# Moving the first four levels of a triangular inverse from TensorE to 16x16 blocks on VectorE, in a gated DeltaNet layer on eight cores

## The chip, the cores and the metric

One Trainium2 chip, all 8 cores. Each core runs the same program on its own window of tokens and writes 64 of the 512 output tokens; the cores exchange nothing. The metric is the device time in microseconds of the slowest core. Engines are called by the profile's names: PE (TensorE matmuls; PEld its weight loads), DVE (VectorE), ACT (ScalarE), POOL (GpSimd) and SP (SyncE, which issues every DMA here).

## What is computed

One layer of a gated DeltaNet followed by a SwiGLU block. For each of 16 heads the mixer needs, per chunk of tokens, the inverse of a unit lower triangular matrix (the kernel takes chunks of 128 tokens):

```
L = jnp.where(strict, jnp.einsum('bnhid,bnhjd->bnhij', k_beta, kc) * decay, 0.0)
sol = lax.linalg.triangular_solve(L + eye, rhs, left_side=True, lower=True, unit_diagonal=True)
...
def step(S, xs):
    ...
    v_new = u_i - jnp.einsum('bhcd,bhde->bhce', w_i, S)
    ...
    S = S * jnp.exp(g_last)[..., None, None] + jnp.einsum('bhcd,bhce->bhde', k_dec, v_new)
```

Before it stand an RMS norm, one projection to q, k, v, z and gates, a causal convolution of four taps and SiLU; after it a gated norm, the output projection, and the feed-forward block (1024 to 2816 to 1024). All is float32.

## The kernel before, in words

The 16 heads are worked off in eight groups of two (`delta_rule(g)`, once per engine). Every engine's program is written out by hand in a fixed order, engines meet only at semaphores, and an engine runs its program strictly in order.

**The inverse.** For each head `a` of the group and each of four chunks `t`, `amat` holds the 128x128 unit triangular matrix. It is inverted by doubling the block size seven times (`LEVELS = 1..7`). Each level is one half step per head, 14 half steps in all (`half0` to `half13`). In a half step PE forms four products for the next level (L928), DVE multiplies them with a table into `pmat` (L1605), PE applies `pmat` to `yr` (L935), and ACT copies the result back to `yr` (L1274). Half step n needs the `pmat` and the copied `yr` of half step n-2. A group begins with eight transposes of `amat` (L905).

**The fill.** Between those steps PE projects the keys and values of the next group: 24 pieces `project_kv` of three matmuls each (L694), one per half step and ten in the windows that follow the half steps. A tile is eight pieces; DVE brings a finished tile from its PSUM bank to `raw` (`evac_kv`, L1419), and from the third group on all these tiles use one bank, so the first piece of a tile waits for the evacuation of the tile before it.

**The chain of the group before.** The recurrence of group g-1 runs beside the half steps of group g, as hops: `z` and `s` (PE, then an ACT or DVE step), and `k`, which on PE waits for the state (`s_done`) that DVE has made from the `s` hop (L1543, L1545); DVE then forms `rbuf` from it (L1532). Before, `s0` stands in half1 and `k1` in half2, and so on, one hop to a half step.

**The windows.** After the half steps follow a residual correction (`xmat`, products L962, `fmat` L1622, product L980, `yfin`), the turning of the values, the key products of the next group and, on DVE, the making of the next `amat` (L1496, L1504).

**Other work.** DVE convolves keys and values (L1464 for the first tap, L1467 for the others). POOL splits the raw weights into `whi` and `wlo` (L655, L657) and masks the decay rows `dcmat` (L511), which ACT exponentiates (L1204). SP loads weights and, per group, the 512 KB of decay rows. Ahead of group 0 stand the norm, the gates, the q projection and the keys and values of group 0; the z projection (L729) fills group 0. Behind group 7 stand the output projection and the feed-forward block (L1076, L1097), whose 35 MB of weights are loaded as buffers come free.

Of the kernel before, what the change touches and what calls it, by code (L numbers as in the profile page):

```python
# [47 lines left out]
RING = 4  # L48
RAW_RING = 4
# [4 lines left out]
LEVELS = (1, 2, 3, 4, 5, 6, 7)  # L54
NL = len(LEVELS)

IDENT, INCL, UNSEEN, PAIR = range(4)
LEVEL0 = 4
GATE_COLS = 2 * HEADS
NCONST = LEVEL0 + NL  # L60
# [13 lines left out]
ORDER = [f"half{n}" for n in range(HALVES)] + [f"window{n}" for n in range(5)]  # L74
FILL_FIRST = dict(zip(ORDER, [2] + [3] * 13 + [2, 2, 2, 4, 99]))
FILL = dict(zip(ORDER, [1] * 14 + [2, 0, 2, 3, 99]))
FILL_LAST = dict(zip(ORDER, [1, 0] * NL + [0, 0, 1, 0, 0]))

# [6 lines left out]

def fill_items(g):
    key = [("kv", (g + 1, 0), k) for k in range(KD)]
    values = [("kv", (g + 1, u), k) for u in range(1, TILES_GROUP) for k in range(KD)]
    if g == 0:
        turns = [("qt", c, 0) for c in range(2)]  # L90
        return turns + key + [("z", n, k) for n in range(NZ) for k in range(KD)] + values
    if g < GROUPS - 1:
        return key + values
    return [("out", 0, h) for h in range(sum(FILL_LAST.values()))]


def stream_order():

    tiles = [("kv", (0, 0)), ("kv", (0, 1)), ("q", 0), ("kv", (0, 2)), ("q", 1)]
# [9 lines left out]
TWO_BANKS = STREAM.index(("kv", (2, 0)))  # L109
# [11 lines left out]
def items_before(g, step):  # L121

    plan = FILL_FIRST if g == 0 else FILL_LAST if g == GROUPS - 1 else FILL
    return min(sum(plan[name] for name in ORDER[:ORDER.index(step) + 1]), len(fill_items(g)))


def tile_ends(g):
# [7 lines left out]
HOPS = [("z", 0), ("s", 0), ("k", 1), ("z", 1), ("s", 1), ("k", 2), ("z", 2), ("s", 2), ("k", 3), ("z", 3), ("o", 3),  # L135
        ("turn", 3)]
HOP_HALF = dict(zip(HOPS[:-1], list(range(10)) + [HALVES - 1]))
DECAY_HALF = 6
DECAY_TILES = 2
TAP_HALVES = (3, 4, 5, 6, 8, 9)  # L140
SILU_HALF = 9
SILU_HALF_LAST = 7
# [11 lines left out]
def shape_constants():  # L154
# [4 lines left out]
            eye - ((col == row + 1) & (row % 2 == 0)).astype(np.float32)]  # L159
# [7 lines left out]
def build(nc, x_tiles, x_own, columns, ba_cols, kv_tiles, wide_tiles, out_tiles, ffn_tiles, down_tiles, fin_w, consts, out, decay_rows):  # L167
    with ExitStack() as ctx:
# [75 lines left out]
        split_at = place[0]  # L244
        whi = [sb(f"whi{s}", [P, HALF, P], F32R) for s in range(RING)]
        wlo = [sb(f"wlo{s}", [P, HALF, P], F32R) for s in range(RING)]
# [269 lines left out]
        def _(sp):  # L516
# [71 lines left out]
            for g in range(4, GROUPS):  # L588
                load_kv(g)
# [1170 lines left out]
```

## Time and profile before

| | us |
|---|---|
| median of 3 runs | 484.29 (483.8 to 486.48) |
| the profiled execution, its own time | 483.5 |
| its span, slowest core | 481.7 |
| up to the start of group 0's first transposes | 54.2 |
| groups 0 to 6 | 54.2 to 363.1 |
| group 7 and the end of the output projection | 363.1 to 414.6 |
| feed-forward block and output | 414.6 to 481.7 |
| busy: PE, DVE, ACT, POOL | 461.3, 308.2, 267.2, 143.5 |

The span runs from the first to the last instruction of the slowest core; the execution's own time is 1.8 us more. Times in a trace are counted from the start of the span. A matmul's row runs until its result is out, so rows of successive matmuls overlap; what one costs PE is read from start to start.

### The profile page before, as it was taken

To read this page: it belongs to the slowest core of one execution; us is meant where nothing else is said; L and a number is where in the kernel's file an instruction comes from. 1 tells how busy PE (TensorE), PEld (TensorE's weight loads), DVE (VectorE), ACT (ScalarE), POOL (GpSimd) and SP (SyncE) were. 2 spreads that over 40 slices of the span, in tenths; PEclk is the share of its full clock that TensorE was granted. 3 is DMA by queue.
4 is the path that set the end of the run, shared out by engine and by line. 5 is a ranking of instruction groups with operands and counts; after the bars stand their busy time and mean duration, and the time that the engine had idled before them with its cause. 6 is when DMAs were issued, how large, how long until landed. Compare 5 with 4: busy or idle time off the path is not lost.

```text
span 481.7 us, 7816 instructions; the slowest of 8 cores (477.9 to 481.7 us)
## 1 busy us (share of the span) xinstructions
PE 461.3 (96%) x2887; PEld 346.5 (72%) x2887; DVE 308.2 (64%) x630; ACT 267.2 (55%) x663; POOL 143.5 (30%) x139
## 2 busy tenths in 40 slices
PE   1999999999999999999999999999999999999996
PEld 1666676688888888898898888888887775233432
DVE  2965769367959895885988589599857753100000
ACT  4626338942695488369459746945875662121111
POOL 1443006342831651393156237316300200000000
PEclk9999999999999999999999999999999999999999
DMA  7984992995301211120121111001507959999980
GB/s 205 362 293 134 348 327 76 315 331 224 110 2 44 86 47 45 44 88 6 40 64 69 46 44 46 1 0 45 175 1 232 310 201 316 336 337 333 352 312 22
DMA packets 10485, 76.71 MB, mean 159 GB/s; under 512 B 1168, under 2 KB 1616, under 8 KB 6992
## 3 DMA queue, kind: packets, MB, share of 16 engines
q1 hardware_dynamic: 10448, 76.22, 47.2%
q8 instruction: 23, 0.38, 0.3%
q14 instruction: 14, 0.11, 0.1%
HBM read 75.92 MB, written 0.29 MB: 158 GB/s over the span
## 4 chain that ended last, share of the span: by engine, by line
PE 78%; ACT 5%; DMA 4%; DVE 3%; issue 1%; POOL 0%; DVEq 0%; ACTq 0%
PE bank L694 23%; PE bank L935 10%; PE bank L1076 8%; PE bank L928 7%; PE bank L1097 4%; DMA dcmat<-decay_rows 4%; PE bank L744 3%; PE bank L962 3%; PE bank L853 2%; PE bank L706 2%; PE bank L860 2%; ACT yr L1274 2%; PE bank L832 2%; PE bank L948 2%; PE bank L756 1%; PE bank L971 1%
## 5 line engine op out<-in xcount | busy, mean ns | idle before, releaser
L1274 ACT CAST yr<-bank 128x512 fp32r<-128x512 f32 (+1 forms) x224 | 107.0, 534 | 78.8 <-PE bank L935 78.7
L694 PE MATMUL bank<-h_hi,wlo 128*128 128x512 f32 x192 | 86.7, 452 | 10.0 <-DVE wlo L1388 8.4
L1605 DVE TENSOR_TENSOR pmat<-bank,cst 128x512 fp32r<-128x512 f32 x112 | 76.1, 681 | 6.0 <-PE bank L905 3.2
L935 PE MATMUL bank<-yr,pmat 128*128 128x256 f32 (+1 forms) x448 | 74.9, 290 | 2.1 <-ACT yr L1274 0.7
L694 PE MATMUL bank<-h_hi,whi 128*128 128x512 f32 x192 | 76.8, 400 | 0.0
L694 PE MATMUL bank<-h_lo,whi 128*128 128x512 f32 x192 | 76.3, 397 | 0.0
L655 POOL CAST whi<-wraw 128x512 fp32r<-128x512 f32 x47 | 35.6, 757 | 116.5 <-PE bank L694 94.1
L928 PEld LDWEIGHTS bank<-pmat,yr 128*128 128x128 f32 x384 | 54.4, 190 | 20.0 <-DVE pmat L1605 8.7
L935 PEld LDWEIGHTS bank<-yr,pmat 128*128 128x128 f32 x448 | 59.9, 191 | 8.6 <-issue 6.0
L657 POOL TENSOR_TENSOR wlo<-wraw,whi 128x512 fp32r<-128x512 f32 x47 | 64.9, 1382 | 3.8
L928 PE MATMUL bank<-pmat,yr 128*128 128x128 f32 x384 | 56.9, 270 | 1.0 <-ACT yr L1274 0.6
L1467 DVE SCALAR_TENSOR_TENSOR va<-raw,cols,va 128x512 f32<-128x512 f32 x48 | 50.8, 1058 | 0.0
L694 PEld LDWEIGHTS bank<-h_hi,wlo 128*128 128x128 f32 x192 | 37.1, 193 | 17.5 <-DVE h_lo L1383 11.4
L694 PEld LDWEIGHTS bank<-h_hi,whi 128*128 128x128 f32 x192 | 36.8, 191 | 8.5
L694 PEld LDWEIGHTS bank<-h_lo,whi 128*128 128x128 f32 x192 | 37.1, 193 | 4.0 <-issue 0.2
L1419 DVE TENSOR_TENSOR raw<-bank,rs_row 128x512 f32<-128x512 f32 x24 | 16.5, 688 | 30.4 <-PE bank L694 29.2
L639 POOL TENSOR_TENSOR kdec<-ktok,cd 128x512 f32<-128x512 f32 x16 | 20.4, 1297 | 38.4 <-PE bank L860 38.4
L1694 DVE TENSOR_TENSOR acts<-bank,sg 128x256 f32<-128x256 f32 (+1 forms) x6 | 2.4, 402 | 44.5 <-ACT sg L1359 44.5
L1622 DVE SCALAR_TENSOR_TENSOR fmat<-bank,cst 128x512 fp32r<-128x512 f32 x16 | 11.0, 690 | 25.2 <-PE bank L962 25.2
L508 POOL COPY qhat<-dcmat 128x128 f32<-128x128 f32 x7 | 2.0, 290 | 79.3 <-DMA dcmat<-decay_rows 79.3
L1317 ACT ACTIVATE vn<-bank,nk 128x128 f32<-128x128 f32 x60 | 16.4, 383 | 12.8 <-PE bank L971 12.8
L1467 DVE SCALAR_TENSOR_TENSOR kf<-raw,cols,kf 128x512 f32<-128x512 f32 x24 | 23.2, 965 | 0.1
(216 smaller groups left out, 746.5 us busy)
## 6 DMA issues: line engine op xcount, KB each, us to landing
big<-in_wide_tiles SPq DMA_DIRECT2D x6, 2048.0 KB, 18.1
wraw<-in_kv_tiles SPq DMA_DIRECT2D x23, 512.0 KB, 3.7
late<-in_ffn_tiles SPq DMA_DIRECT2D x5, 2048.0 KB, 14.3
big<-in_out_tiles SPq DMA_DIRECT2D x4, 2048.0 KB, 19.3
big<-in_ffn_tiles SPq DMA_DIRECT2D x4, 2048.0 KB, 16.7
late<-in_down_tiles SPq DMA_DIRECT2D x3, 2048.0 KB, 20.4
dcmat<-decay_rows SPq DMA_DIRECT2D x8, 512.0 KB, 3.8
last<-in_ffn_tiles SPq DMA_DIRECT2D x2, 2048.0 KB, 17.9
```

Source lines behind the costliest of these rows:

```text
L639: nc.gpsimd.tensor_tensor(kdec[:, a, :, :], ktok[:, :, :], per_token(cd[:, g, a, :]), ALU.mult).then_inc(kdec_done, 1)
L655: nc.gpsimd.tensor_copy(whi[slot][:, :, :], src).then_inc(hi_ready, 1)
L657: nc.gpsimd.tensor_tensor(wlo[slot][:, :, :], src, whi[slot][:, :, :].bitcast(F32), ALU.subtract).then_inc(lo_ready, 1)
L694: mm = nc.tensor.matmul(bank[stream_bank(st)][:, :], w[m % RING][:, k % HALF, :], r[:, k, :], start=(k == 0 and j == 0), stop=(k == KD - 1 ...
L928: mm = nc.tensor.matmul(b4[a][:, t, :], yr[:, a, t, 1, :], pmat[:, a, t, :], start=True, stop=True)
L935: mm = nc.tensor.matmul(dst, pmat[:, a, t, :], src, start=True, stop=True)
L1076: mm = nc.tensor.matmul(bank[c % 3][j * OWN:(j + 1) * OWN, 0:width], h2[:, k % HALF, k // HALF, :], slot[:, k, cols], start=(n == 0), stop ...
L1097: mm = nc.tensor.matmul(bank[Y_BANK][hf * OWN:(hf + 1) * OWN, :], acts[:, k0 + k, :], by_rows(slot)[:, k, hf * COLS:(hf + 1) * COLS], star ...
L1274: op = nc.scalar.copy(yr[:, a, 2 * hf:2 * hf + 2, lo_half:hi_half, :], pair[:, :, lo_half:hi_half, :])
L1419: nc.vector.tensor_tensor(raw[:, u, PADC:PADC + T], bank[stream_bank(STREAM.index(("kv", (g, u))))][:, :], rs_row[:, :], ALU.mult).then_in ...
L1467: nc.vector.scalar_tensor_tensor(out=acc, in0=src, scalar=tap, in1=acc, op0=ALU.mult, op1=ALU.add).then_inc(done if j == 0 else step, 1)
L1605: nc.vector.tensor_tensor(pmat[:, a, :, :], b4[a][:, :, :], over_tiles(LEVEL0 + i), ALU.mult).then_inc(pm_done, 1)
```

## The change

The inverse starts from blocks of 16x16 instead of 1x1. Levels 1 to 4 are gone from PE, and levels 5, 6 and 7 are left, behind one base step that applies the block inverses: 8 half steps per group instead of 14. The eight diagonal blocks of each of the group's eight matrices, 64 blocks, are written by DMA to DRAM and gathered so that each block lies in one partition of `blk_a`; DVE inverts all 64 at once in three parts of 5, 8 and 4 instructions (`solve`), and a second DMA to DRAM and eight more bring the result back as `packed`, from which DVE makes the first `pmat` (`spread_solved`). To have time for this, keys are prepared two groups ahead: `amat`, `ktok` become double, `kf` fourfold. To find the room, the rings of raw and of split weights shrink from four to three. The first tap of each convolution moves from DVE to ACT. The z projection moves from group 0 to before it. The fill has one piece in each half step and one in a new place `mid` behind each; `k` hops move there.

```
-LEVELS = (1, 2, 3, 4, 5, 6, 7)
-NL = len(LEVELS)
+BASE = 16
+LEVELS = (5, 6, 7)
+NL = 1 + len(LEVELS)
...
-RING = 4
-RAW_RING = 4
+RING = 3
+RAW_RING = 3
...
+HOP_AT = {("z", 0): "half0", ("s", 0): "half1", ("k", 1): "mid1", ("z", 1): "half2", ("s", 1): "half3", ("k", 2): "mid3",
+          ("z", 2): "half4", ("s", 2): "half5", ("k", 3): "mid5", ("z", 3): "half6", ("o", 3): "half7"}
+V_TAPS = (1, 2, 3)
+K_TAPS = (5, 6, 7)
+SOLVE_PARTS = (3, 4, 5)
...
+            def load_blocks(g):
+                sp.wait_ge(a_done, 2 * g + 2)
+                sp.dma_start(unsolved.rearrange("m x -> (m x)")[0:P * 2 * NT * P].rearrange("(p x) -> p x", p=P),
+                             amat[g % 2][:, :, :, :].rearrange("p a t i -> p (a t i)")).then_inc(unsolved_out, 16)
+                sp.wait_ge(unsolved_out, 16 * (g + 1))
+                blocks = unsolved[:, 0:BASE * 2 * NT * P].rearrange("m (r q i) -> m q r i", r=BASE, i=P)[:, :, :, 0:BASE]
+                for m in range(BLOCKS):
+                    sp.dma_start(blk_a[m * 2 * NT:(m + 1) * 2 * NT, 0:BASE * BASE].rearrange("q (r i) -> q r i", i=BASE),
+                                 blocks[m, :, :, :]).then_inc(blocks_in, 16)
+            def load_solved(g):
+                sp.wait_ge(solve_step, SOLVE_STEPS * (g + 1))
+                sp.dma_start(solved, blk_x[:, 0:BASE * BASE]).then_inc(solved_out, 16)
+                sp.wait_ge(solved_out, 16 * (g + 1))
+                for m in range(BLOCKS):
+                    sp.dma_start(packed[m * BASE:(m + 1) * BASE, :, :],
+                                 solved[m * 2 * NT:(m + 1) * 2 * NT, :].rearrange("q (i j) -> i q j", j=BASE)).then_inc(packed_in, 16)
...
+            for g in range(GROUPS - 1):
+                load_blocks(g + 1)
+                if g + 2 < GROUPS:
+                    load_rows(g + 2)
+                if g == 0:
+                    for n in range(NZ):
...
+                        sp.dma_start(flat_cols(big[s]), out_tiles[n * P:(n + 1) * P, :]).then_inc(big_in[s], 16)
+                for u in range(TILES_GROUP):
+                    n = 4 + TILES_GROUP * (g + 1) + u
+                    if n < len(KV_ORDER):
+                        load_kv_tile(n)
+                    if u == 0:
+                        load_solved(g + 1)
...
+            def first_taps_v(g, a):
+                evacuated(act, STREAM.index(("kv", (g, 1 + a))))
+                if g > 0:
+                    act.wait_ge(vt_done, g * 2 - 1 + a)
+                nc.scalar.activation(va[:, a, :], raw[:, 1 + a, PADC:PADC + T], ACT.Copy, scale=cw[:, g, 2 + a, PADC:CONV]).then_inc(v_first, 1)
...
+            def spread_solved(g):
+                dve.wait_ge(packed_in, 16 * BLOCKS * (g + 1))
+                for a in range(2):
...
+                    nc.vector.tensor_tensor(pmat[:, a, :, :].rearrange("p t (m j) -> p t m j", j=BASE),
+                                            packed[:, NT * a:NT * (a + 1), :].unsqueeze(2).to_broadcast([P, NT, BLOCKS, BASE]),
...
                 for n in range(HALVES):
                     i, a = n // 2, n % 2
-                    dve.wait_ge(p_done, g * HALVES + n + 1)
                     if i > 0:
+                        dve.wait_ge(p_done, g * P_HALVES + n - 1)
                         dve.wait_ge(yr_done, g * HALVES + n - 1)
-                    nc.vector.tensor_tensor(pmat[:, a, :, :], b4[a][:, :, :], over_tiles(LEVEL0 + i), ALU.mult).then_inc(pm_done, 1)
+                        nc.vector.tensor_tensor(pmat[:, a, :, :], b4[a][:, :, :], over_tiles(LEVEL0 + i - 1), ALU.mult).then_inc(pm_done, 1)
+                    if n > 0:
+                        chain_at_step(f"half{n - 1}")
+                        evac_with(f"mid{n - 1}")
+                        chain_at_step(f"mid{n - 1}")
                     evac_with(f"half{n}")
                     beside_level(n)
```

DVE's program from the second half step of a middle group to hop k1 and one tap behind it, before: `va` are convolution taps, `pmat` the level tables, `state` and `rbuf` the chain's hops s0 and k1.

```order
L1605 TENSOR_TENSOR pmat<-bank,cst 128x512
L1582 TENSOR_TENSOR yr<-amat,cst 128x4x128
L1584 TENSOR_TENSOR dg_111<-cst,dcmat 128x64
L1605 TENSOR_TENSOR pmat<-bank,cst 128x512
L1543 COPY state<-bank 128x128 x2
L1464 TENSOR_SCALAR va<-raw,cols 128x512 x2
L1605 TENSOR_TENSOR pmat<-bank,cst 128x512
L1532 SCALAR_TENSOR_TENSOR rbuf<-bank,gates,vn 128x128 x2
L1467 SCALAR_TENSOR_TENSOR va<-raw,cols,va 128x512
```

The stretch that stands there now; `blk_` rows are part 0 of the block inverse.

```order
L1561 SCALAR_TENSOR_TENSOR va<-raw,cols,va 128x512 x2
L1797 TENSOR_TENSOR pmat<-bank,cst 128x512
L1740 COPY state<-bank 128x128 x2
L1729 SCALAR_TENSOR_TENSOR rbuf<-bank,gates,vn 128x128 x2
L1561 SCALAR_TENSOR_TENSOR va<-raw,cols,va 128x512 x2
L1797 TENSOR_TENSOR pmat<-bank,cst 128x512
L1561 SCALAR_TENSOR_TENSOR va<-raw,cols,va 128x512 x2
L1635 TENSOR_SCALAR blk_x<-blk_a 64x8
L1619 TENSOR_TENSOR blk_t<-blk_a,blk_x 64x16
L1624 TENSOR_REDUCE blk_x<-blk_t 64x4x2
L1619 TENSOR_TENSOR blk_t<-blk_a,blk_x 64x24
L1624 TENSOR_REDUCE blk_x<-blk_t 64x4x2
```

Two taps now stand ahead of the first state. Behind the last row follow one more `pmat` and the second state (L1742), so four taps, two table products and part 0 stand between the first `rbuf` and the second state.

PE's program from hop s0 (written with `zbuf,kdec`) to hop k1 (`state,kf`), before:

```order
L860 MATMUL bank<-zbuf,kdec 128x128 x2
L694 MATMUL bank<-h_hi,wlo_94 128x512
L694 MATMUL bank<-h_lo,whi_90 128x512
L694 MATMUL bank<-h_hi,whi_90 128x512
L928 MATMUL bank<-pmat,yr 128x128 x4
L935 MATMUL bank<-yr,pmat 128x256 x4
L832 MATMUL bank<-state,kf_109 128x256
```

And now, with hop s2 and hop k3 of a middle group:

```order
L927 MATMUL bank<-zbuf,kdec 128x128 x2
L746 MATMUL bank<-h_hi,wlo_89 128x512
L746 MATMUL bank<-h_lo,whi_91 128x512
L746 MATMUL bank<-h_hi,whi_91 128x512
L899 MATMUL bank<-state,kf_107 128x256
```

The half step that stood between the two hops is gone from between them; one fill piece is left. It is so for s0 and k1 and for s1 and k2 too.

SP's program for a middle group, now; `unsolved` and `solved` are the DRAM tensors of the two round trips:

```order
L562 DMA unsolved<-amat_97 128x1024
L567 DMA blk_a<-unsolved 8x16x16 x8
L556 DMA dcmat<-decay_rows 128x1024
L547 DMA wraw_85<-in_kv_tiles 128x1024
L573 DMA solved<-blk_x 64x256
L576 DMA packed<-solved 16x8x16 x8
L547 DMA wraw_86<-in_kv_tiles 128x1024
```

Before, this stretch held the decay rows and three weight tiles alone.

## Rows read from the trace of the kernel before

**Rows 1.** Busy time by stretch: middle group, last group; window, length, PE, PEld, DVE, ACT, POOL
```profile
236.90:278.60 41.70, 41.46 (x284) 36.85 (x283) 33.44 (x68) 28.42 (x74) 18.66 (x17) 1.00 0.16 52
363.10:414.60 51.50, 49.60 (x331) 33.87 (x330) 30.07 (x72) 26.02 (x64) 2.49 (x2) 1.00 0.85 280
```
**Rows 2.** Chain that ended last, in order: start, us, what
```profile
111.88 0.70 PE bank L694 x3
...
236.95 0.87 PE bank L905 x8
...
363.06 0.87 PE bank L905 x8
...
415.50 7.02 PE bank L1076 x32
```
**Rows 3.** PE weight loads in one half step: start, us, what
```profile
242.47 0.64 PEld L928 LDWEIGHTS bank<-pmat,yr 128*128 128x128 f32 x4
243.03 0.54 PEld L935 LDWEIGHTS bank<-yr,pmat 128*128 128x128 f32 x4
243.51 0.31 PEld L832 LDWEIGHTS bank<-state,kf 128*128 128x128 f32 x2
```
**Rows 4.** DVE's groups in a middle group: count, busy us, mean ns, idle before
```profile
L1605 DVE TENSOR_TENSOR pmat<-bank,cst 128x512 fp32r<-128x512 f32 x14 | 9.5, 679 | 0.2 <-PE bank L935 0.2
L1467 DVE SCALAR_TENSOR_TENSOR va<-raw,cols,va 128x512 f32<-128x512 f32 x6 | 5.8, 975 | 0.0
L1467 DVE SCALAR_TENSOR_TENSOR kf<-raw,cols,kf 128x512 f32<-128x512 f32 x3 | 3.0, 1013 | 0.0
L1532 DVE SCALAR_TENSOR_TENSOR rbuf<-bank,gates,vn 128x128 f32<-128x128 f32 x6 | 1.8, 344 | 0.3 <-PE bank L832 0.2
L1480 DVE TENSOR_SCALAR s<-ksum 128x4 f32<-128x4 f32 x1 | 0.2, 159 | 0.0
```
**Rows 5.** ACT's groups in the same middle group
```profile
L1274 ACT CAST yr<-bank 128x512 fp32r<-128x512 f32 x20 | 10.8, 591 | 6.1 <-PE bank L935 6.1
L1230 ACT COPY zbuf<-bank 128x256 f32<-128x256 f32 x4 | 1.6, 390 | 0.0
L1287 ACT ACTIVATE va<-va 128x512 f32<-128x512 f32 x2 | 1.3, 652 | 0.0
```
**Rows 6.** DVE's timeline from the correction to the group's end
```profile
271.24 0.69 DVE L1622 SCALAR_TENSOR_TENSOR fmat<-bank,cst 128x512 fp32r<-128x512 f32 x1 [0.20 <-PE bank L962]
...
276.10 2.62 DVE L1504 TENSOR_TENSOR amat<-amat,cst 128x512 f32<-128x512 f32 x2
278.64 0.68 DVE L1419 TENSOR_TENSOR raw<-bank,rs_row 128x512 f32<-128x512 f32 x1
```
**Rows 7.** PE's timeline around the key products and the residual products
```profile
265.55 0.50 PE L694 MATMUL bank<-h_hi,wlo 128*128 128x512 f32 x1
...
269.25 1.95 PE L962 MATMUL bank<-xmat,amat 128*128 128x128 f32 x16
270.95 0.47 PE L694 MATMUL bank<-h_hi,wlo 128*128 128x512 f32 x1
```
**Rows 8.** The decay rows: POOL's masking (min/median/max ns), DMA from issue to landing
```profile
L511 POOL TENSOR_TENSOR dcmat<-dcmat,cst x14: 1269/1734/1796, 76.7 to 329.6; 128x512 f32<-128x512 f32 x14
DMA to landing us min/median/max: 3.5/3.8/18.6
```
**Rows 9.** DMA in the chain, and the smallest write to DRAM, to its landing
```profile
57.63 18.65 DMA dcmat<-decay_rows
...
decay_rows<-gc_rows SPq DMA_DIRECT2D x1, 32.0 KB, 2.4
```
**Rows 10.** Ahead of and in group 0: amat, the second q tile, a z piece
```profile
47.50 6.87 PE bank L706 x16
...
50.20 1.28 DVE L1504 TENSOR_TENSOR amat<-amat,cst 128x512 f32<-128x512 f32 x2
...
65.99 1.51 PE L729 MATMUL bank<-big,h_own 128*64 128x256 f32 x12
```

More of the change, by code:

```diff
@@ L73, with kv_order @@
 HALVES = 2 * NL
[L74 to L77, printed above, removed]
+P_HALVES = HALVES - 2
+ORDER = [f"{part}{n}" for n in range(HALVES) for part in ("half", "mid")] + [f"window{n}" for n in range(5)]
+FILL = dict(zip(ORDER, [1, 1] * HALVES + [2, 1, 2, 3, 99]))
+FILL_LAST = dict(zip(ORDER, [1, 0] * HALVES + [0, 0, 0, 0, 0]))
 CHAIN_HEADS = ((1, 1), (0, 1), (0, 1))
 NZ = 4
-def fill_items(g):
[L87 to L94, printed above, removed]
+def kv_order():
+    order = [(0, 0), (1, 0), (0, 1), (0, 2)]
+    for g in range(GROUPS - 1):
+        order += ([(g + 2, 0)] if g + 2 < GROUPS else []) + [(g + 1, 1), (g + 1, 2)]
+    return order
+KV_ORDER = kv_order()
+def fill_items(g):
+    if g == GROUPS - 1:
+        return [("out", 0, h) for h in range(sum(FILL_LAST.values()))]
+    tiles = ([(g + 2, 0)] if g + 2 < GROUPS else []) + [(g + 1, 1), (g + 1, 2)]
+    return [("kv", tile, k) for tile in tiles for k in range(KD)]
 def stream_order():
-    tiles = [("kv", (0, 0)), ("kv", (0, 1)), ("q", 0), ("kv", (0, 2)), ("q", 1)]
+    tiles = [("kv", (0, 0)), ("kv", (1, 0)), ("q", 0), ("kv", (0, 1)), ("kv", (0, 2)), ("q", 1),
+             ("z", 0), ("qt", 0), ("qt", 1)] + [("z", n) for n in range(1, NZ)]
     for g in range(GROUPS):
@@ L822, in _ @@
             for k in range(HALF, KD):
+                project_kv(0, 1, k)
+            for k in range(KD):
                 project_kv(0, 2, k)
@@ L1115, in _ @@
                 down(i)
[L1116 to L1117 removed]
+            pe.wait_ge(own_squared, 2)
+            nc.tensor.matmul(bank[3][:, 1:2], same_token[:, :], small[:, 2:3], start=True, stop=True).then_inc(own_summed, 1)
         @block.scalar
@@ L1223, in _ @@
             key_length(0)
-            evac_q(1)
+            for a in range(2):
+                take_unit(0, a)
+                take_a(0, a)
+            for a in range(2):
+                for first in range(0, NT, DECAY_TILES):
+                    decay(1, a, first)
+            act.preload_act_table_set(SILU_SET)
+            silu_k(1)
+            evac_q(1)
+            take_keys(1)
+            evac_z(0)
+            for c in range(2):
+                evac_qt(c)
+            for n in range(1, NZ):
+                evac_z(n)
+            act.preload_act_table_set(NLE_SET)
             def hop(g, kind, t):
```

645 lines of the change are left out of this document (374 added, 271 removed).

## The prediction, made before the change was run

> **What bounds the kernel now.** I read the busy time by stretch first: in a middle group PE is busy for 41.5 of 41.7 us and DVE for 33.4 [rows 1], so the group goes at PE's pace, and the chain that ended last runs on PE from group to group. Three groups lie between 236.95 and 363.06: 42.04 us each [rows 2]. Then the timelines, for what stands close behind PE. At the group's end DVE is not slack at all. The residual products end at 270.95 [rows 7]; DVE corrects, makes the next `amat`, and its evacuation of the last tile ends at 278.64 + 0.68 = 279.32 [rows 6], which is where PE's first fill piece of the new group can start. So 8.4 us at the boundary are as long on DVE as on PE. In the half steps PE hides the rest: a step's products and its pieces cover ACT's copy and DVE's table product.
>
> **What goes away.** On PE, per group: eight transposes, 0.87 [rows 2], and in six half steps two sets of four products. Their weight loads follow each other at 0.56 (242.47 to 243.03) and 0.48 (to 243.51) [rows 3]; I take 0.46 for a set where others follow closely, so 12 x 0.46 = 5.5, together 6.4 us. Eight groups give 51 us; if all of it came through, 483.5 would become 432. On DVE, per group: eight table products at 0.68 (-5.4), about two first `yr` products (-1.35) and two of the first taps (-1.4, priced as a table product) [rows 4].
>
> **What DVE gets.** Two `spread` products (+1.4) and the block inverse in 17 small operations. A 4-element operation takes 0.159 and a 512-element one 0.68 [rows 4], that is about 0.15 plus 1.04 us per 1000 elements. Part 0 (5 operations of 8 to 24 elements) is then 1.0 with the gaps of a dependent chain, part 1 (8 of 16 to 64) 1.8, part 2 (4 of 512) 2.85: 5.65 per group. DVE's sum stays nearly level (-1). Its **order** does not: the solve stands between the hops of the chain, and PE now reaches the hops sooner.
>
> A page's rule speaks against the reduces: by the Trainium skill, "VectorE: DVE Perf Modes", Rules for kernel authors, `tensor_reduce` is the slowest DVE operation. No reduce of this size stands in the rows; I price it as the products, and use the upper bound below for it.
>
> **The new middle group, laid out from its first fill piece, T.** A fill piece (three matmuls, L694) is 0.7 [rows 2], a hop's products 0.45 (priced as one set), a half step's two sets 0.9.
> First half step: 1.6 on PE, results out 0.3 later, ACT's two casts 1.2, `zbuf` 0.4, then ACT's new first tap 0.65 (priced as its 652 ns function of 128x512) [rows 5]: 4.1. The second half step is off PE at 4.35; its casts end at 5.85, ACT's second first tap at 6.5. DVE has two taps ahead of the table product and the first state, so it ends the second tap (0.975 [rows 4]) at 7.5, the product at 8.2, the state at 8.7. PE wants the state for `k1` at 5.5 (`s0` and one piece behind 4.35): **3.2 us of waiting**, with all later pieces queued behind it.
> `k1` to `k2`: on DVE `rbuf` 0.7 [rows 4], four taps 3.9, two table products 1.4, part 0 1.0, state 0.6: 7.6, with the hop 0.45 ahead of it, so `k2` at 16.9. PE has only 5.4 of its own there: wait 2 to 3.
> `k2` to `k3`: raw evacuation 0.7 (beside the hop), `rbuf` 0.7, part 1 1.8, table product 0.7, part 2 2.85, key tap 1.0 [rows 4], product 0.7, state 0.6: `k3` at 26.0, wait about 3.
> `k3`, `rbuf` and attention 1.1, tap 1.0, table product 0.7: 29.2; the last set 0.45, output hop 0.6, piece 0.7: 31.0.
> From there to the end of the residual products: 1.0 waiting for the bank of the tile just finished, two pieces 1.4, transposes 0.9, turning of keys 0.45, key products 0.9, one piece 0.7, residual 1.8, that is 7.1 (before, 265.55 to 270.95 [rows 7] plus what stood ahead): 38.1. Then DVE's unchanged boundary, 8.4: **46.5 per group** against 42.0, **+4.5**. Over groups 1 to 5: **+22.3**.
> Bounds: if the two unit additions of 1.3 (2.62 for both [rows 6]) no longer stand ahead of the evacuation's start, and taps run at 0.74 (a table product plus a tenth), 44.4; if a reduce costs half as much again and each DVE operation waits 0.05 more, 49. So -10 to +12 on the sum.
>
> **The way to group 1.** `amat` of group 0 is made at 51.5 [rows 10]. Its 512 KB go out behind two z weights of 2 MB. Decay rows behind such loads took 18.65 [rows 9] against 3.8 else [rows 8]. By the Trainium skill, "DMA: Bandwidth & Descriptors", Queues, rings and completion order, descriptors are consumed in the order of the ring; the trace agrees by that 18.65. I take half of those loads to be still ahead: written at 58, eight gathers issued by 61.5, blocks in at 63.5, and decay rows (1), behind them in SP's program, in at 66. POOL masks them, 2 x 1.7 [rows 8]: 69; ACT's exponentials and SiLU stand in front of the keys of group 1 in its program: 73. PE wants those keys at 47.5 + 5.5 (eight pieces) + 6.9 (second q tile [rows 10]) = 60: **13 us of waiting**, with the whole z projection behind. Then 1.35, z 16.2 (12 matmuls are three pieces, 1.51 [rows 10], so 0.5 for each of 32), q's turning 1.7: group 0 starts at 92.3. It has 23.7 to the point where a middle group has 31.0 (no chain): 116. `packed` of group 1 stands behind 8.4 MB of output tiles and lands near 125, so the spread is late and costs 3.3. 116 + 7.1 + 8.4 + 3.3 = 134.8, where before 111.88 stands [rows 2]: **+22.9**. Uncertain: -14 if the blocks and rows land by 60.
>
> **The end.** Group 6 prepares no keys: 31.0 less two key taps' 2.0, then transposes and residual 2.7, correction 3.0, so 34.7 against 42.25: **-7.5**. Group 7 has six half steps and no transposes less, 6.4, of 51.5, where PE is busy 49.6 [rows 1]; 1.9 go to the chain, which now follows faster: **-4.5**. The feed-forward block has one buffer less but its last weights arrive behind what PE has to do first; I take 0 from 415.5 [rows 2] on, and 3 as the upper bound.
> Sum: 483.5 + 22.9 + 22.3 - 7.5 - 4.5 = 516.7, **517 us**. It is made on the profiled execution (483.5), 0.8 below the median, 484.29; I leave that.
>
> **Rivals.**
> A. *PE stays the bound.* DVE's share falls or stays, the waits at `k` are taken from its idle 8 us a group [rows 1], and a group takes 42 - 6.4 to 34. With the loss ahead of group 0 that is 483.5 + 13 - 51 = 446 (432 without it). For it: DVE is 8 us short of full. Against: its order puts 7.6 us between two hops of which PE fills 5.4. It decides if a hop's state comes within one piece of PE's need. Chance 0.10.
> B. *Half the waits.* The taps wait for ACT less, the chain's waits overlap those for banks, so a group takes 40: 5 x (-2) + 22.9 - 12 gives 484, 480 to 492. Chance 0.12.
> C. *The round trips are slow.* Nothing in the trace gathers in runs of 64 bytes; 32 KB to DRAM took 2.4 [rows 9], half a megabyte in 512-byte runs 3.8 [rows 8]. If the eight gathers come one after another at 2.4 each, the blocks are 19 us behind `amat`, which just meets part 0 in the second pair of half steps, and the eight of `packed` reach the next group's spread late: +2 to +6 per group on the 517, 530 to 545. Chance 0.13.
> By the Trainium skill, "DMA: Bandwidth & Descriptors", Measured, transfers under 64 KB are dominated by their descriptors, and its anatomy gives about 2.0 us of fixed cost; an estimate by that page is 8 x 2.0 = 16 us if they do not overlap, and 2 to 4 if they do.
>
> **How the numbers follow.** The likeliest case, with the bounds above, 500 to 533: 0.62. A 0.10, B 0.12, C 0.13, anything else 0.03. What a measurement of this kernel tells from no change is about 0.5%, 481.9 to 486.7. Faster: A, a quarter of B, and some of the rest: 0.15. Same: 0.05. Slower: 0.80. The range leaves out A and the ends of C: 482 to 540.
>
> **What would show it.** Right: PE waits at the `k` hops (L899) for DVE's states (L1740, L1742) 2 to 3 us each, three times a group; the first piece of a group waits for DVE's `raw` (L1515); groups 46.5 apart; the turn of the keys of group 1 waits from 60 to 73; group 0 starts at 92, group 1 at 135. A: PE busy over 95% in middle groups. C: DVE waits at L1635 for `blk_a` or at the spread for `packed` in middle groups. I would be wrong above all if the loads ahead of the first blocks are through by 55, or if DVE catches up within the fill of a half step.

## The result, and the profile after

The changed kernel takes **545.34 us** (median of 4 runs, 543.32 to 549.61) against 484.05 (4 runs, 481.7 to 486.48): ratio 1.128, 95% interval 1.118 to 1.137. Slower was forecast, but 517 with a range up to 540: the time lies 28 us above the forecast and 5 above the range. The profiled execution took 543.3, its slowest core spans 541.5. Some executions show a lower clock on one die and take longer; the times below leave them out, except in experiments 5 to 8, where most executions were of that kind.

The chain that ended last gives the stage times (start, us, what; the first fill pieces of groups 0 to 6, then the first feed-forward product):

```profile
96.72 0.89 PE bank L746 x3
...
142.92 0.97 PE bank L746 x3
...
192.39 0.96 PE bank L746 x3
...
239.63 0.97 PE bank L746 x3
...
287.24 0.97 PE bank L746 x3
...
335.88 0.96 PE bank L746 x3
...
384.40 0.96 PE bank L746 x3
...
475.35 7.02 PE bank L1133 x32
```

Against them stand 111.88 for group 1 and 415.50 for the feed-forward block before [rows 2]. Group 7's first piece is one of the output projection, at 419.20 (shown below with group 7). The forecast's stages beside the measured ones:

| stage | forecast | measured | miss |
|---|---|---|---|
| up to group 0 | 92.3 | 96.7 | +4.4 |
| group 0, to group 1 | 42.5 | 46.2 | +3.7 |
| groups 1 to 5, each | 46.5 | 48.3 | +9.0 in all |
| group 6 (to 419.2) | 34.7 | 34.8 | +0.1 |
| group 7 and output projection | 47.1 | 56.15 | +9.1 |
| feed-forward block and output | 66.2 | 66.15 | 0 |

Busy time by stretch of a middle group after (window, length, PE, PEld, DVE, ACT, POOL, granted clock, DMA share, GB/s), to set beside 41.46 us of PE in 41.70 before [rows 1]:

```profile
239.60:287.20 47.60, 38.71 (x225) 32.83 (x225) 34.63 (x74) 25.73 (x67) 18.14 (x17) 0.93 0.19 59
```

PE idles 8.9 us of 47.6 and is granted less than full clock; DVE is busy a little longer than before. The PE timeline of that group shows where (start, us, shape, idle before and what ended it):

```profile
239.63 0.50 PE L746 MATMUL bank<-h_hi,wlo 128*128 128x512 f32 x1 [1.70 <-DVE raw L1515]
...
247.84 0.70 PE L899 MATMUL bank<-state,kf 128*128 128x256 f32 x2 [2.42 <-DVE state L1740]
...
257.53 1.22 PE L899 MATMUL bank<-state,kf 128*128 128x256 f32 x2 [3.48 <-DVE state L1742]
258.19 0.99 PE L746 MATMUL bank<-h_hi,wlo 128*128 128x512 f32 x1
...
267.09 0.70 PE L899 MATMUL bank<-state,kf 128*128 128x256 f32 x2 [0.48 <-DVE state L1742]
```

The three k hops wait for DVE's states, as forecast: 8.2 us after the group's first piece (8.7 was worked out), 17.9 (16.9) and 27.5 (26.0). Behind the 3.5 us of idling PE runs at its lower level: from 257.5 to 263.6 the granted clock is 0.50 (1.2 GHz of 2.4), and `k2` takes 1.22 in place of 0.70. PE comes late to `k3` for that, so the third wait is 0.5 and not about 3. DVE's timeline says why the states are late:

```profile
243.56 0.75 DVE L1561 SCALAR_TENSOR_TENSOR va<-raw,cols,va 128x512 f32<-128x512 f32 x1 [3.51 <-ACT va L1276]
246.04 0.75 DVE L1561 SCALAR_TENSOR_TENSOR va<-raw,cols,va 128x512 f32<-128x512 f32 x1 [1.73 <-ACT va L1276]
...
247.31 0.48 DVE L1740 COPY state<-bank 128x128 f32<-128x128 f32 x2
...
249.11 1.41 DVE L1561 SCALAR_TENSOR_TENSOR va<-raw,cols,va 128x512 f32<-128x512 f32 x2
...
251.03 3.25 DVE L1561 SCALAR_TENSOR_TENSOR va<-raw,cols,va 128x512 f32<-128x512 f32 x2
254.21 0.57 DVE L1635 TENSOR_SCALAR blk_x<-blk_a 64x8 f32<-64x8 f32 x1
...
255.21 0.94 DVE L1619 TENSOR_TENSOR blk_t<-blk_a,blk_x 64x24 f32<-64x24 f32 x1
256.19 0.17 DVE L1624 TENSOR_REDUCE blk_x<-blk_t 64x8 f32<-64x24 f32 x1
```

DVE stands idle for 5.2 us until ACT has made the two first taps, and the state stands behind both. Then a pair of taps takes 1.41 once and 3.25 the next time, and a product of 24 elements 0.94, where the reduce behind it takes 0.17. POOL's timeline beside it:

```profile
249.99 0.67 POOL L532 COPY qhat<-dcmat 128x128 f32<-128x128 f32 x1 [14.63 <-DMA dcmat<-decay_rows]
250.74 2.99 POOL L535 TENSOR_TENSOR dcmat<-dcmat,cst 128x512 f32<-128x512 f32 x2
```

The long pair of taps lies beside POOL's mask, the short one all but ahead of it. POOL had idled 14.6 us for the decay rows. In group 6 POOL has no rows to mask and does nothing beside these operations (it idles from 392.7 to 406.4); the same pair, the same product, and the two large products of part 2 took:

```profile
395.78 1.40 DVE L1561 SCALAR_TENSOR_TENSOR va<-raw,cols,va 128x512 f32<-128x512 f32 x2
...
397.70 0.18 DVE L1619 TENSOR_TENSOR blk_t<-blk_a,blk_x 64x24 f32<-64x24 f32 x1
...
403.47 1.04 DVE L1619 TENSOR_TENSOR blk_t<-blk_a,blk_x 64x512 f32<-64x512 f32 x1
...
405.26 1.12 DVE L1619 TENSOR_TENSOR blk_t<-blk_x,blk_u 64x512 f32<-64x512 f32 x1
```

So the taps and the small products are short when POOL is idle; the two large ones are not. In the middle group they took 1.02 and 1.17, with POOL idle beside them too (259.9 to 266.7).

Ahead of group 0 the largest wait of PE is the one forecast (engine, line, what it waited for: us, times, longest); the next row is DVE's in group 0:

```profile
PE bank L818 <- ACT kf L1241: 15.4, 1, 15.4
```
```profile
DVE pmat L1684 <- DMA packed<-solved: 9.8, 1, 9.8
```

And group 7, where PE's pieces are those of the output projection (four products, 1.08 at full clock). Its timeline, and the stretch behind the wait (length, PE, clock, DMA share, GB/s):

```profile
419.20 1.08 PE L796 MATMUL bank<-big,ost 128*64 128x512 f32 x4
...
428.14 1.22 PE L899 MATMUL bank<-state,kf 128*128 128x256 f32 x2 [3.12 <-DVE state L1740]
429.29 1.97 PE L796 MATMUL bank<-big,ost 128*64 128x512 f32 x4
...
439.15 0.70 PE L899 MATMUL bank<-state,kf 128*128 128x256 f32 x2 [0.70 <-DVE state L1742]
```
```profile
428.00:438.00 10.00, 9.86 (x32) 0.51 0.80 303
```

### The profile page after: what moved, and what is told of

Same layout as the page of the kernel before. It is cut to its first block, busy times and chain, and to the rows that moved or that the text cites. A ratio compares the mean times of both kernels' runs of the same rounds, so it can differ in the third digit from the quotient of the medians.

```text
span 541.5 us, 7005 instructions; the slowest of 8 cores (528.9 to 541.5 us)
## 1 busy us (share of the span) xinstructions
PE 441.8 (82%) x2439; PEld 319.4 (59%) x2439; DVE 304.5 (56%) x680; ACT 240.7 (44%) x603; POOL 146.3 (27%) x141
## 4 chain that ended last, share of the span: by engine, by line
PE 49%; DVE 29%; DMA 8%; issue 6%; ACT 5%; SPq 1%; POOL 1%; DVEq 0%; ACTq 0%; POOLq 0%
PE bank L746 12%; PE bank L1133 7%; DVE blk_t L1619 6%; DVE va L1561 5%; PE bank L1154 4%; PE bank L994 3%; PE bank L899 3%; PE bank L781 3%; PE bank L796 3%; DVE amat L1594 3%; DVE pmat L1797 3%; DMA dcmat<-decay_rows 2%; PE bank L1019 2%; DMA solved<-blk_x 2%; PE bank L987 2%
## 5 line engine op out<-in xcount | busy, mean ns | idle before, releaser
L1359 ACT CAST yr<-bank 128x256 fp32r<-128x256 f32 (+1 forms) x128 | 55.1, 483 | 139.4 <-PE bank L994 139.3
L1561 DVE SCALAR_TENSOR_TENSOR va<-raw,cols,va 128x512 f32<-128x512 f32 x48 | 44.2, 947 | 46.2 <-ACT va L1276 46.2
L899 PE MATMUL bank<-state,kf 128*128 128x256 f32 x42 | 18.3, 526 | 41.8 <-DVE state L1742 24.1
L994 PE MATMUL bank<-yr,pmat 128*128 128x256 f32 (+1 forms) x256 | 45.8, 306 | 1.7 <-DVE pmat L1797 1.7
L994 PEld LDWEIGHTS bank<-yr,pmat 128*128 128x128 f32 x256 | 40.1, 215 | 5.1 <-DVE pmat L1797 2.1
L987 PEld LDWEIGHTS bank<-pmat,yr 128*128 128x128 f32 x192 | 32.8, 218 | 14.0 <-issue 6.3
L899 PEld LDWEIGHTS bank<-state,kf 128*128 128x128 f32 x42 | 7.7, 229 | 50.2 <-DVE state L1742 29.8
L987 PE MATMUL bank<-pmat,yr 128*128 128x128 f32 x192 | 31.5, 292 | 2.3 <-DVE pmat L1797 1.8
L1797 DVE TENSOR_TENSOR pmat<-bank,cst 128x512 fp32r<-128x512 f32 x48 | 32.6, 678 | 1.3 <-PE bank L994 0.9
L1133 PE MATMUL bank<-big,h 128*64 128x512 f32 x64 | 28.3, 595 | 0.0
L1729 DVE SCALAR_TENSOR_TENSOR rbuf<-bank,gates,vn 128x128 f32<-128x128 f32 x48 | 14.6, 346 | 22.8 <-PE bank L899 10.4
L1889 DVE TENSOR_TENSOR acts<-bank,sg 128x256 f32<-128x256 f32 (+1 forms) x6 | 2.4, 402 | 44.5 <-ACT sg L1446 44.5
## 6 DMA issues: line engine op xcount, KB each, us to landing
big<-in_wide_tiles SPq DMA_DIRECT2D x6, 2048.0 KB, 14.6
late<-in_ffn_tiles SPq DMA_DIRECT2D x5, 2048.0 KB, 15.7
```

The source lines that it names most:

```text
L899: mm = nc.tensor.matmul(chain_in, kf[g % KF_RING][:, t, :], state[:, :, :].rearrange("p a i -> p (a i)"), start=True, stop=True)
L987: mm = nc.tensor.matmul(b4[a][:, t, :], yr[:, a, t, 1, :], pmat[:, a, t, :], start=True, stop=True)
L994: mm = nc.tensor.matmul(dst, pmat[:, a, t, :], src, start=True, stop=True)
L1133: mm = nc.tensor.matmul(bank[c % 3][j * OWN:(j + 1) * OWN, 0:width], h2[:, k % HALF, k // HALF, :], slot[:, k, cols], start=(n == 0), stop ...
L1359: op = nc.scalar.copy(yr[:, a, 2 * hf:2 * hf + 2, 0:parts, :], pair[:, :, 0:parts, :])
L1561: nc.vector.scalar_tensor_tensor(out=acc, in0=src, scalar=cw[:, g, 1 + tile, j:j + 1], in1=acc, op0=ALU.mult, op1=ALU.add).then_inc(done i ...
```

## The experiments

Theories at the start: **A**, DVE's order holds up the states of the chain; **B**, DVE's sum of work is the limit; **C**, the waits lower PE's clock and that is what costs. Later, **D**: other loops of nearly the same length stand behind the first. Line numbers shift by a few between these kernels. "Turns" is the start of PE's turns behind the half steps (L1005; L948 before); from one group's to the next is a group's length. In the changed kernel these lengths are 55.3 from group 0 to 1, then 47.2, 47.6, 48.6, 48.5, 41.6 and, to group 7, 36.6.

**1. States first.** DVE's loop over half steps goes by pairs (`level` is the table product):

```
-                for n in range(HALVES):
...
+                for n in range(2, HALVES + 1, 2):
+                    if n < HALVES:
+                        level(n)
+                        level(n + 1)
+                    chain_at_step(f"half{n - 1}")
...
+                    chain_at_step(f"mid{n - 1}")
+                    beside_level(n - 1)
...
+                        beside_level(n)
```

> Only DVE's order inside the half steps is changed: the two table products of a pair of half steps, then the chain's state, then rbuf, and only then the taps and the part of the solve that stood ahead. Every instruction stays. Theory A (the order: the states stand behind taps and solve, so PE waits 2.4, 3.5 and 0.5 us at the three k hops, and the half clock follows from those waits): the waits at k fall below 1 us each, a middle group goes from 47.5 to 40 to 43 us, the kernel from 545 to 505 to 520. Theory B (the sum: DVE and ACT simply have too much work in a group, wherever it stands): the wait moves behind the taps, a group stays above 46, the kernel above 535.

548.05 us, ratio 1.132 (1.125 to 1.139): nothing gained. Yet the waits at k did go. PE's waits from 245.4 to 294, a middle group with the wait behind it, and DVE's wait at its end:

```profile
PE bank L746 <- DVE raw L1515: 6.4, 3, 2.7
PE bank L746 <- POOL wlo L704: 1.8, 1, 1.8
PE bank L899 <- DVE state L1742: 1.0, 2, 0.8
```
```profile
281.10 1.30 DVE L1684 TENSOR_TENSOR pmat<-packed,cst 128x512 fp32r<-128x512 f32 x2 [3.55 <-DMA packed<-solved]
```

6.4 us at the k hops became 1.0. The evacuations took part of their place: the 6.4 in the first row counts the first pieces of two groups (2.7 and 1.7) and the piece behind the half steps (2.1, where the changed kernel has 0.8). A late split and a late `packed` stand beside them. The middle groups are 46.2 to 48.4 long, about 1 us shorter each. The solve now ends later, and its round trip is no longer hidden: on the way to group 7 DVE waits 7.1 us for `packed` and PE 5.7 behind it, and the intervals to group 1 and to group 7 are 5.1 and 3.1 longer. That took the gain back. Theory A was right on what PE waited for and wrong on what it was worth.

**2. First taps of the values back on DVE**, at the group's start:

```
-                    if n < 2:
-                        first_taps_v(g, n)
...
+                    if n == 0:
+                        nc.vector.tensor_scalar(va[:, a, :], raw[:, 1 + a, PADC:PADC + T], cw[...], None, ALU.mult)
```

> Only the first taps of the values are moved back from ACT to DVE, at the start of the group. Theory A (order and latency: DVE stands idle 3.5 and 1.7 us at the start of a group because the first tap on ACT stands behind two copies): the first state comes about 2 us sooner, a middle group goes from 47.5 to about 45.5, the kernel to 530 to 537. Theory B (the sum of DVE's work): two operations of 0.4 to 0.7 us more on DVE, so 545 to 552.

525.48 us, ratio 1.088 (1.083 to 1.094), 20 us gained with more work on DVE: theory B falls as the first limit. The largest part is in group 7, where from turn to turn 29.6 us pass instead of 36.6: the first state is nearly in time (0.6 us of waiting, not 3.1), and the granted clock there is 1.00 throughout. The four middle groups (46.7, 45.2, 49.2, 43.7) gained 7.1 together.

**3. No solve.** `solve` keeps its first instruction (`SOLVE_STEPS = 1`).

> The block inverse is left out but for its first instruction (16 of 17 operations go, the blocks that come back are unfinished), all DMAs stay. Theory A: the state before k2 comes about 1.5 us sooner and the one before k3 about 5.5 us, the half clock goes too, a group takes 41 to 43 us, the kernel 505 to 518. Theory C (the clock or other waits set the pace, the solve lies beside them): a group stays above 46, the kernel above 535.

526.06 us, ratio 1.088 (1.084 to 1.092). Sixteen operations gave 19 us where 27 to 40 were expected; middle groups took 43.8 to 47.2, so the next limit lies only 1.4 to 4.7 us below.

**4. PE kept busy.** Ahead of `fill(f"mid{n}")` for n = 1, 3, 5 of groups 1 to 6:

```
+                        for _ in range((9, 13, 9)[n // 2]):
+                            nc.tensor.matmul(bank[...][:, :], h_lo[:, 0, 0:P], h_lo[:, 0, :], start=False, stop=False)
```

> Ahead of the piece before each k hop of groups 1 to 6 PE gets 9, 13 and 9 further 128x512 products (0.23 us each) of the small halves of the input into the open sum, which fill most of its wait and change the output slightly. PE then hardly idles and its clock should stay at 1.00. Theory A (DVE's order sets the pace, the half clock of 6.5 us a group lies mostly beside DVE's work on the second stretch): a group gains at most 1 us, the kernel stays between 537 and 548. Theory C (the half clock is what the change costs beyond the waits): a group gains 3 us, the kernel goes to 522 to 530.

545.07 us, ratio 1.128 (1.123 to 1.133). The clock of a middle group (242.4 to 290) is now full, the group is not shorter:

```profile
242.40:290.00 47.60, 43.24 (x256) 1.00 0.19 60
```

Theory C falls for this group: the half clock lay beside DVE's work. It does not fall for all. In groups 1, 4 and 5 of the changed kernel the clock falls once more behind `k3`, where no wait for a state follows (0.63 from 314.3 to 318.9): from `k3` to the piece that waits for `raw` 8.1 to 8.2 us pass there, and 6.8 in groups 2 and 3. With the filler the intervals to groups 4 and 5 are 0.8 and 1.1 shorter, and the one to group 2 is 2.7 longer, so the total hides it.

**5. to 8., on one chip** on which the kernel before took 496 to 501 us, so no interval stands beside them; their ratios are of medians against that slower kernel before and can't be set beside 1.128. The length of groups says more. Decay rows first in SP's program (5, 6 and 8):

```
-                load_blocks(g + 1)
-                if g + 2 < GROUPS:
-                    load_rows(g + 2)
+                if g + 2 < GROUPS:
+                    load_rows(g + 2)
+                load_blocks(g + 1)
```

> The changed kernel with one edit in SP's program: in each group the decay rows are loaded ahead of the write and the eight gathers of the block inverse, not behind them. Theory D (two loops of nearly one length: the order on DVE first, and behind it rows, POOL's mask, POOL's splits, PE's pieces, held up by the write and the gathers): alone this gives nothing, because the k hops still wait for DVE: 538 to 548. If the rows were the first limit and the waits at k only follow from them: a group at 41 to 43 and the kernel at 505 to 520.

551.26, ratio 1.108; groups 45.4 to 47.9, 1.0 shorter on average, while the interval to group 1 is 6.5 longer. The time lies above the expected 538 to 548, on a chip where the kernel before took 13 us more as well; the groups fit theory D. Group 7 shows something else. It has the same wait of 3.12 us, but the clock stays at 1.00 behind it, and it takes 32.2 us, not 36.6:

```profile
427.74 0.70 PE L899 MATMUL bank<-state,kf 128*128 128x256 f32 x2 [3.12 <-DVE state L1740]
...
434.29 0.70 PE L899 MATMUL bank<-state,kf 128*128 128x256 f32 x2 [0.70 <-DVE state L1742]
```

From `k1` to `k2` 6.55 us pass, and 11.01 in the changed kernel (428.14 to 439.15), with the same products and the same wait ahead of `k2`: the half clock costs 4.5 us there.

> States first on DVE, first taps of the values on DVE, decay rows first on SP. Theory D: both loops are cut, so a middle group takes 39 to 42 (e1, with the order alone, had 47.5) and the kernel 500 to 512; POOL no longer waits 15 us for the rows. Theory B (DVE's sum): above 530.

545.66, ratio 1.097; groups 46.9, 46.3, 43.5, 43.5. DVE's order, ACT's taps and the rows are all dealt with, and the group still is 43.5: now PE waits 3.7 us for evacuations that stand behind taps and solve and 3.1 at the k hops, and DVE 3.4 us for `packed`.

> The changed kernel with the way to group 1 alone changed: DVE evacuates the last value tile ahead of the first solve, ACT turns to the keys of group 1 ahead of their decay, SP loads the second z weight behind the first round trip and the output tiles one per group behind the solved blocks. If the 15.4 us of waiting for the keys of group 1 and the 9.8 us for packed are what the prologue and group 0 lost: PE's wait at L818 below 3 us, group 1 starts 20 to 26 us sooner than 142.9, the kernel 520 to 527. If the loads or POOL's splits are late anyway: group 1 starts at 135 or later, the kernel above 535.

564.32, ratio 1.134: the first reading is refuted. The second came: group 1 starts at 138.6, and in place of the keys PE waits 15.3 us for z weights. An output tile at the end of each group now lies ahead of the next `amat` write and decay rows; the middle groups took 53.5, 51.4, 51.3 and 47.3.

> All edits of the two kernels above together. If the gains add up (middle groups about 40.5, group 1 starting at about 120): 478 to 490, about level with the kernel before the change. If the round trips or DVE's sum bind: 495 to 515.

545.03, ratio 1.095: outside both expected ranges. The same waits for z weights came, and middle groups of 51.0, 47.4, 48.6 and 43.9.

**9. Taps and rows**, with DVE's order unchanged.

> The order on DVE as in the changed kernel, first taps of the values on DVE, and the decay rows first on SP. Theory D (behind DVE's order the decay rows come next: the run with the taps alone had POOL idle 15.7 us for them and PE 3.3 us for POOL's split): POOL gets the rows about 4 to 8 us sooner, PE's wait for the split goes, a middle group takes 42 to 44.5 us against 46.5 with the taps alone, and the ratio to the kernel before falls from 1.088 to 1.05 to 1.07. If the rows only filled idle time: the ratio stays within 1.08 to 1.095.

532.59, ratio 1.100 (1.095 to 1.105): **worse** than the taps alone. The rows came sooner (POOL waited 10.1 us for them, not 15.7), and with them POOL's mask and splits. DVE's two pairs of taps with the taps alone, and with the rows first too:

```profile
244.88 1.40 DVE L1559 SCALAR_TENSOR_TENSOR va<-raw,cols,va 128x512 f32<-128x512 f32 x2
...
246.80 1.41 DVE L1559 SCALAR_TENSOR_TENSOR va<-raw,cols,va 128x512 f32<-128x512 f32 x2
```
```profile
249.24 2.83 DVE L1559 SCALAR_TENSOR_TENSOR va<-raw,cols,va 128x512 f32<-128x512 f32 x2
...
252.59 2.86 DVE L1559 SCALAR_TENSOR_TENSOR va<-raw,cols,va 128x512 f32<-128x512 f32 x2
```

**10. Keys of group 1 early** (ACT: `silu_k(1)`, `take_keys(1)`, `evac_z(0)` ahead of `decay(1)`; DVE: `evac_kv(0, 2)` ahead of `solve(0)`).

> The changed kernel, where on the way to group 0 ACT turns to the keys of group 1 and z ahead of the decay of group 1 and DVE evacuates the last value tile ahead of the first solve; nothing else. PE's wait at L818 falls from 15.4 to below 3 us and the granted clock stays at 1.00 there. If this wait is what the prologue cost: group 0 starts at 80 to 86 in place of 97.5 and the kernel comes 10 to 15 us sooner, ratio 1.10. If the z weights or the round trips are the limit behind it: the time moves to a wait at the z projection or in group 0 and the ratio stays above 1.115.

546.67, ratio 1.130 (1.124 to 1.135): no gain. The wait at L818 is gone, and this stands in its place (the traced execution took 554.5):

```profile
PE bank L781 <- DMA big<-in_wide_tiles: 15.1, 2, 10.5
```

**11. Output tiles one per group, right behind `load_solved`.**

> The changed kernel with the four output tiles of 2 MB loaded one per group behind the gathers of packed, not together ahead of them in group 0. The 9.8 us that DVE waited for packed in group 0 fall below 3, group 1 starts 6 to 9 us sooner, the ratio is 1.11 to 1.12. If a 2 MB load in a group delays that group's own loads and round trips: groups 1 to 3 take 1 to 3 us more each and the ratio stays at 1.125 or above.

536.61, ratio 1.110 (1.105 to 1.114), as expected: from group 0's turns to group 1's 48.8 us pass, not 55.3, and DVE waits 2.5 us for `packed`, not 9.8. The same loads behind the last weight tile of a group (experiment 7) went with longer groups.

**12. Edits of 9, 10 and 11 together.**

> All edits of the three kernels above together. If they add: middle groups 42 to 44, group 1 starting near 118 to 125, the kernel 492 to 505, ratio 1.02 to 1.04. If one limit follows the other here too: ratio 1.05 to 1.08. Neither beats the kernel before.

517.17, ratio 1.069 (1.063 to 1.075): the second reading, one limit follows the other.

**13. The two edits that gained, 2 and 11.**

> The changed kernel with two edits that gained alone: the first taps of the values on DVE (ratio 1.088 alone) and the output tiles loaded behind packed (1.110 alone); the unchanged changed kernel has 1.128. If they are independent terms of the sum: 1.128 - 0.040 - 0.018 = 1.070, 515 to 521 us. If the second hides behind the first: 1.08 to 1.09.

514.81, ratio 1.063 (1.059 to 1.067): the terms add, even slightly more than in full (1.070 was expected).

**14. Half the z weights**, on kernel 10.

```
-            load_wide(0, 4)
-            load_wide(1, 5)
```

> The kernel with ACT turned to the keys of group 1 early, but the last two of the four 2 MB z weights are not loaded: their products read the q weights that lie in the same buffers. Theory Z (the prologue is bound by the z weights: two buffers come free only as q ends, so with ACT's wait gone PE waited 15.1 us for them instead): those waits go, group 0 starts at 80 to 86 in place of 97.5, the kernel has a ratio of 1.09 to 1.10. If something else is late (round trips, splits): above 1.115.

538.5, ratio 1.112 (1.107 to 1.118), between the two. Group 0's turns start at 111.4, not 125.2 (126.6 in kernel 10), so with the keys early the z weights bind the prologue; but group 0 then waits 17.2 us for `packed`, which still stands behind the output tiles, and hands 7 of the 14 us back.

**15. A constant in place of the mask.**

> The changed kernel, where POOL writes a constant over the decay rows of groups 1 to 7 in place of adding the mask to them; all waits stay, the decays are wrong. Theory P (DVE's taps and solve run 1.5 to 2 times as long while POOL adds and splits beside them): the pair of taps ahead of part 0 falls from 3.2 to 1.5 us, the state before k2 comes 1 to 2 us sooner, the ratio is 1.105 to 1.12. If DVE's long operations have another cause: 1.122 to 1.133.

541.96, ratio 1.119 (1.114 to 1.124). The pair of taps took 1.79 instead of 3.25, but POOL's splits moved up beside part 0, whose two products went from 0.17 and 0.94 to 0.52 and 1.13. The ratio is at the edge of the expectation, and its interval overlaps that of the changed kernel, so a gain is not shown; that DVE's operations grow beside POOL's is.

**16. Taps on DVE and no solve.**

> First taps of the values on DVE, and the block inverse left out but for its first instruction. Alone they gave 1.088 each. If DVE's chain through the half steps is the limit of the group and both are terms of it: 1.05 to 1.06, a middle group of 42 to 43. If something else (boundary, POOL's splits behind the decay rows) holds the group at 45: 1.075 to 1.09.

516.57, ratio 1.066 (1.061 to 1.071), between the two readings; middle groups 44.6 to 46.0, on average 0.7 shorter than with the taps alone. With DVE freed twice, PE waited 3.7 us for a split. In kernel 13 the same wait, and POOL ahead of it:

```profile
239.80 0.76 PE L745 MATMUL bank<-h_hi,wlo 128*128 128x512 f32 x1 [4.58 <-POOL wlo L703]
```
```profile
234.74 0.29 POOL L532 COPY qhat<-dcmat 128x128 f32<-128x128 f32 x1 [16.82 <-DMA dcmat<-decay_rows]
```

**17. and 18. POOL's mask later**, on kernel 13 (`part == 3` in 18):

```
-                elif g >= 0 and part == 1 and g + 2 < GROUPS:
+                elif g >= 0 and part == 2 and g + 2 < GROUPS:
                     mask_rows(pool, nc.gpsimd, g + 2)
```

> The kernel with first taps on DVE and output tiles behind packed (1.063), and POOL masks the decay rows one split later. Theory Q (POOL's wait of 16.8 us for the rows holds up a split, and PE waits 4.6 us for it): that wait goes, a middle group falls from 46 to 42 to 43.5, the ratio to 1.02 to 1.04. If DVE's operations grow as POOL's splits move beside them, or DVE's sum is next: 44.5 or more, 1.05 to 1.065.

510.42, ratio 1.052 (1.049 to 1.055); middle groups 44.4 to 44.9: a gain, but of the second reading's size.

> As the run before, the mask two splits later. Theory Q: as good as one split later or better, unless the decay of the next but one group comes late on ACT and holds up its copies of the half steps: then ACT waits for POOL's mask in half3 and the ratio is above that of the run before.

508.73, ratio 1.048 (1.045 to 1.051), not clear of the run before. The wait for POOL's split is gone in both; in its place PE's waits of a middle group of 18 (220 to 265) are

```profile
PE bank L898 <- DVE state L1739: 3.9, 2, 3.3
PE bank L745 <- DVE raw L1512: 2.5, 2, 1.7
```

that is, the k hops again. This is the best version found, 36.6 us below the changed kernel and still 23.8 above the kernel before.

## Why the forecast was right on the sign and wrong on the size

- **What bounds the kernel, what goes away**: right. The waits at three k hops, at the boundary (1.7 us for `raw`) and at the keys of group 1 came at the places named; rival A (PE stays the bound) did not come, nor did rival C in middle groups, where no row shows DVE waiting for `blk_a` or `packed`.
- **Group 7** (-4.5 forecast, +4.6 measured: 56.2 for 51.6): the step that failed most, 9.1 us of the miss. The forecast took only the removed half steps. It left 1.9 us to the chain, as before. But the wait for the first taps comes here too, 3.1 us, and two more of 0.7 behind it. For what follows there was no term at all: 10 us at half clock, with pieces of 1.97 for 1.08, and here PE is the bound, so they count in full. Experiment 2 removes both and gains 7.0 there: 2.5 of waiting (0.6 for 3.1) and 4.5 of clock, the same 4.5 by which experiment 5, with the wait and without the half clock, is shorter.
- **The middle group** (46.5; measured 47.2 to 49.5, on average 48.3, within the bound of 49): the layout held to within 1 us at `k1` and `k2` and to 1.5 at `k3`, and from there to the group's end 20.1 us passed for 20.5. The mis-sized terms are the operations of the solve and the taps. With POOL at work, part 0 took 2.15 for 1.0 (254.21 to 256.36) and one pair of taps 3.25 for 1.95; the other pair, 1.41, gave 0.5 back. The 0.975 for a tap was a mean: in the same group before, single taps took 0.73 to 1.63. Part 2 took 3.6 for 2.85 (261.6 to 265.3) for another reason: its two products of 512 elements, priced at 0.68 from a table product, take 1.0 to 1.2 with POOL idle. "DVE's sum stays nearly level (-1)" became +1.2 (34.63 busy for 33.44 [rows 1]). One small term was off the other way: two first taps on DVE took 0.87 in kernels 2 and 9, so 0.44 each was saved, not 0.68.
- **The clock in middle groups**: no term, and about 1.3 us in each of groups 1, 4 and 5 (8.1 to 8.2 for 6.8, experiment 4), so an estimate of 4 of the 9.0 us.
- **The way to group 0** (92.3, measured 96.7): the wait came (15.4 for 13) and by the chain named, rows, mask, ACT. But `amat` was made at 53.7, not 51.5, its write landed at 60.9, not 58, and the rows at 70.0, not 66; that is the miss. The forecast also never asked when the last z weights land: experiments 10 and 14 show them as a second limit of the same length, since two of the four come into buffers that q frees late. In the trace before, with z in group 0, PE does not wait for them.
- **Group 0** (+3.7): `packed` came late behind the output tiles, forecast as a loss of 3.3; DVE waited 9.8 and PE 4.2 behind it, and experiment 11 gained 6.5 us there. PE also waited 2.5 for a split and 3.4 for table products, for which there was no term.
- **The end**: right, 66.15.

The waits that were named came, and the sign with them. The size missed the range by a wait that was worked out for the middle groups and not carried to group 7, by the clock, and by DVE operations priced too low: some without POOL beside them, some from a row of another form.

The picture of the middle group was also too simple. The forecast named one loop, DVE's order. Experiments 1, 3, 6, 16, 17 and 18 point to several loops within about 4 us of each other: DVE's order (47.6), the decay rows behind the `amat` round trip with POOL's splits queued behind the mask (45 to 46), the solve with its own round trip (46 in experiment 1, 43.5 in 6). These lengths are read from the waits that were left in each run; no run isolates a loop. So experiments 1, 3, 6, 16 and 17 gave less than their price. Experiment 2 gave more, 20 us for 8 to 15, by the 7.0 in group 7, which its expectation had left out as the forecast had. What holds the group at 44.5 in experiment 17 stays open between DVE's sum beside POOL and the k hops. Two other parts of the change were never put back alone: the z projection into group 0, which would test how much of the prologue's loss is the change's own, and the rings of four weight tiles, which may have hidden POOL's wait for the rows.

## What to carry to other kernels

When work is taken off the engine that was the bound, lay out every loop near the old period, not only the one that comes next; here three lay between 43.5 and 47.6 us, above the old 42.0, and 6.4 us of PE per group bought nothing. When a wait is worked out for a repeated stage, carry it to the last one too, and ask whether a lowered clock behind it lies on the path. When independent work is moved out of a stage (the z projection), ask what it had been hiding: here its own weight loads. And a DMA put into a queue in program order can delay what stands behind it: the same 2 MB loads gained 1.8% behind the solved blocks, and behind the weights (experiment 7) three groups were 2.7 to 6.3 us longer than in the changed kernel, though on a chip that was slower itself.

## What the runs showed of the hardware

- Several of DVE's operations with two inputs in SBUF grew beside POOL's mask and splits: a pair of taps from 1.40 to 2.83 to 3.25, a 24-element product from 0.19 (kernel 2) to 0.94 to 1.13, five times and more. The reduces, with one input, stayed at 0.17 and 0.68, and the table products, whose one input is in PSUM, at 0.68. By the Trainium skill, "SBUF — State Buffer", Who interferes with whom, a DVE instruction with two inputs in SBUF contends with a GpSimd one that reads SBUF, and not with one that only writes it; the trace agrees by these rows. In experiment 15, where POOL wrote a constant until 258.12, 0.7 us into the pair of taps (257.44 to 259.23), the pair took 1.79; its rest lay beside a split. One operation with a single input grew too: the first of part 0, 64x8, took 0.17 alone (kernel 2), 0.57 in the changed kernel and 1.25 in experiment 15.
- The reduce of 512 elements, which the forecast feared, took 0.68 and was the cheap half of the solve; the product of 512 elements ahead of it took 1.04 and 1.12 with POOL idle (group 6). Two additions of `amat` of the same size, also with both inputs in SBUF, took 1.28 together (L1602, 285.30), so what makes the solve's products long stays open.
- PE's granted clock fell to 0.50 behind the wait of 3.5 us in a middle group, for 6 us, and behind that of 3.1 us in group 7, for 10; in experiment 5 it stayed at 1.00 behind the same 3.1. In that middle group it cost nothing (experiment 4), in group 7 4.5 us.
